# Keeping the first weight sums of a Strassen-like down projection on chip, and 512-column units in the output projection

## The chip, the cores and the metric

The kernel runs on one core of a Trainium2 chip. The metric is device time in microseconds (us) of one execution; a lower time is better. Engines are named as in the profile: PE (TensorE matmul), PEld (its weight loads), DVE (VectorE), ACT (ScalarE), POOL (GpSimd), SP (SyncE, which here only issues transfers). A name with a q behind it, as SPq, is that engine's sequencer.

## The reference, cut to what matters

Two layers, each run for 1024 prompt rows and 64 sample rows (1088 tokens, width 1024). The change touches two products in each layer:

```
xp = xp + concat([mix_p, mem_out_p]) @ w_out[i]        # w_out: 1024 x 1024
...
up   = rms_norm(x) @ w_up                              # 2 x 2816 columns
conv = cb + sum(cw[j] * ext[:, j:j + T] for j in range(3))
out  = (silu(conv[..., :D_FF]) * conv[..., D_FF:]) @ w_down   # w_down: 2816 x 1024
x = x + out
```

Everything is float32. The kernel makes each float32 product from three matmuls of split operands (high part and low part).

## The kernel before, in words

**Output projection** (`pe_out_unit`, `dve_out_unit`). The weight w_out is worked through in 4 units of 256 columns, all 8 row blocks of K at once. `load_cols` brings a unit to `w_raw`, ACT makes its high part `w_hi`, DVE its low part `w_lo` (2048 elements in a partition), one unit ahead of PE. For each of 9 token tiles PE runs 8 blocks of K by 3 matmuls (`mm3`, 256 columns; the tile of 64 sample rows holds the high and low rows side by side and takes 8 x 2), so a unit has 8 x 24 + 16 = 208 matmuls. DVE adds the sums from the accumulator banks into the residual `x`, tile by tile; three banks are in use (CB). For the tile of sample rows it makes two adds one behind the other. Between the third and the fourth unit PE makes some transposes (`pe_past`) that DVE copies (`dve_past`), and PE begins the feed-forward part only when DVE has made its last add.

**Down projection.** It follows the feed-forward units and is a Strassen-Winograd scheme: 7 products (n = 0 to 6) of 11 steps each (KH), so steps s = 0 to 76 with n = s // 11 and k = s % 11. A step takes one 128-row block of w_down or of a sum of such blocks, 512 columns wide, and one block of the gated rows (`gt`) or of a sum of them. ACT makes the high parts (`gh`, `dh`), DVE the low parts (`gl`, `dl`), and PE runs 4 x 3 matmuls of 512 columns. In products 0, 1, 5 and 6 it runs 2 more for the sample rows. The split operands go round a ring of 5 (DRING), so ACT starts step s only after PE has ended step s - 5. SP loads the block of step s into `d_raw` (and `d_two`), a ring of 4 each, when DVE has ended step s - 4.

The order on DVE in one step is written out by hand: `dve_step(s)` first makes the weight sum of step s + 1 (`dve_sum_step`), then `gl` and `dl` of step s, and in some steps a sum of gated rows (`dve_t2_step`, 11 of them from step 23 to step 38).

The weight sums of four products matter here:

- Product 2 (DN_S1, steps 22 to 32): S1 = A01 + A11. Two blocks are loaded, DVE writes the sum over `d_two`, and POOL stores it to the DRAM buffer `wd_s1`.
- Product 3 (DN_S2, steps 33 to 43): S2 = S1 - A00. A00 and the stored S1 are loaded, and POOL stores S2 to `wd_s2`.
- Product 4 (DN_S4, steps 44 to 54): A10 - S2, with S2 loaded back from `wd_s2`.
- Product 5 (DN_S3, steps 55 to 65): a sum of two loaded blocks.

SP's load into a place of the ring from step 26 to step 47 first waits until POOL's store from that place has landed (`wd_st`). POOL comes to these stores behind its 22 loads of gated rows, and keeps two stores under way.

**Drains.** When a product is done, `dve_drain` adds its four banks into `x`, in DVE's order before steps 14, 25, 36, 47, 58 and 69; the seventh comes at the end. `x` itself was stored to DRAM (`kept_f`) before the feed-forward part, whose buffers lie in its place, and comes back in the down projection: tiles 4 to 7, first halves, at steps 11 to 14; tiles 0 to 3 in whole rows (512 KB each) at steps 24, 26, 28 and 30; tiles 4 to 7, second halves, from step 56. A drain waits for the part of `x` that it adds to (`x_ld`).

Of the kernel before, what the change touches and what calls it, by code (L numbers as in the profile page):

```python
# [19 lines left out]
F32 = mybir.dt.float32  # L20
# [6 lines left out]
P = 128  # L27
D = 1024
# [44 lines left out]
def build(nc, A, O, scratch):  # L73
    es = ExitStack()
    with es:
# [291 lines left out]
        proj = scratch  # L367
        kept = nc.dram_tensor("kept_x", (NTOK, D), F32, kind="Internal").ap()
        kept_f = [nc.dram_tensor(f"kept_f{l}", (NTOK, D), F32, kind="Internal").ap() for l in (0, 1)]
        wd_s1 = [nc.dram_tensor(f"wd_s1_{l}", (KH * P, 512), F32, kind="Internal").ap() for l in (0, 1)]  # L370
        wd_s2 = [nc.dram_tensor(f"wd_s2_{l}", (KH * P, 512), F32, kind="Internal").ap() for l in (0, 1)]
        gated = [nc.dram_tensor(f"gated{l}", (DFF, NTOK), F32, kind="Internal").ap() for l in (0, 1)]

# [25 lines left out]
        def load_cols(sp, n, w, c0):  # L399
            v = w[:, bass.ds(c0, UW)].rearrange("(k p) f -> p k f", p=P)  # L400
            load_unit(sp, n, v[:, 0:4, :], v[:, 4:8, :], w_raw[:, 0:4, :], w_raw[:, 4:8, :])

        def split_hi(act, n, par):
            act.wait_ge(wr_ld, 32 * n + 32)
# [1458 lines left out]
        def pe_out_unit(pe, u, n, par, un):  # L1863
            pe.wait_ge(w_ok, n + 1)
            for t in range(NT):
                pe.wait_ge(out_ev, un * 9 + (t + 1))
                for k in range(KT):
                    if t == NPT:
                        last = mm2(pe, ps[:, t % CB, 0:UW], act_hi[:, k, SEQ:NTOK + NS],
                                   w_hi[:, par, k, :], w_lo[:, par, k, :], k == 0, k == KT - 1)  # L1870
                    else:
                        last = mm3(pe, ps[:, t % CB, 0:UW], act_hi[:, k, tok_cols(t)], act_lo[:, k, tok_cols(t)],
                                   w_hi[:, par, k, :], w_lo[:, par, k, :], k == 0, k == KT - 1)
                last.then_inc(w_used if t == NT - 1 else out_mm, 1)

        def dve_out_unit(dve, c, l, u, n, par, un):
            if u + 1 < OUT_U:
                split_lo(dve, n + 1, 1 - par)
            else:
                dve_first(dve, l)  # L1880
            for t in range(NT):
                if l and t in (0, 6):

                    dve.wait_ge(x_ld[3 + t // 6], 48)
                elif l == 0 and t in (0, 4, 6):
                    dve.wait_ge(x_ld[max(0, t // 2 - 1)], 48 if t == 6 else 32)
                if t == NT - 1:
                    dve.wait_ge(w_used, n + 1)
                else:
                    dve.wait_ge(out_mm, un * 8 + (t + 1))  # L1890
                xs = x[0:ROWS[t], t, bass.ds(u * UW, UW)]
                if t == NPT:
                    dve.tensor_tensor(xs, xs, ps[0:NS, t % CB, 0:UW], ALU.add).then_inc(row_sum, 1)
                    dve.wait_ge(row_sum, out_sum0[l] + u + 1)
                    dve.tensor_tensor(xs, xs, ps[NS:P, t % CB, 0:UW], ALU.add).then_inc(out_ev, 1)
                else:
                    dve.tensor_tensor(xs, xs, ps[:, t % CB, 0:UW], ALU.add).then_inc(out_ev, 1)
                if u == OUT_U - 1 and t == 6:
                    dve_diags(dve, c, GROUPS[0])

# [303 lines left out]
        def stored(l, s):  # L2204

            def count(n):
                return sum(1 for q in range(DN_S1 * KH, n) if q % 2 == s % 2)
            return 16 * (l * count((DN_S2 + 1) * KH) + count(s + 1))

        def loads_of(s):  # L2210
            return 1 if s // KH == DN_T4 else 2

        def landed(l, s):

# [20 lines left out]
            return gt[k + KH if n in (0, 6) else k][:, SEQ:NTOK]  # L2235

        def b_right(s):
            return (d_two if DN_S1 <= s // KH <= DN_S3 else d_raw)[s % 4][:, :]

        def act_step(act, l, s):  # L2240
            n, k = step(s)
# [22 lines left out]
        def dve_sum_step(dve, l, s):  # L2264
            n, k = step(s)
            dve.wait_ge(wd_ld[s % 4], landed(l, s))
            raw, two = d_raw[s % 4][:, :], d_two[s % 4][:, :]
            if n > DN_S2:
                dve.wait_ge(st_lo, NSTEP * l + s - 2)
            if n == DN_T4:  # L2270
                dve.tensor_tensor(gt[k + KH][:, LATE], gt[k + KH][:, LATE], gt[k][:, EARLY], ALU.subtract).then_inc(st_sum, 1)
                return
            if n == DN_S3:
                dve.tensor_tensor(gt[k][:, LATE], gt[k][:, LATE], gt[k][:, EARLY], ALU.subtract)
            if n == DN_S1:
                dve.tensor_tensor(two, raw, two, ALU.add).then_inc(st_sum, 1)
            elif n == DN_S4:
                dve.tensor_tensor(two, raw, two, ALU.subtract).then_inc(st_sum, 1)
            else:
                dve.tensor_tensor(two, two, raw, ALU.subtract).then_inc(st_sum, 1)  # L2280
# [33 lines left out]
        def pe_step(pe, l, s):  # L2314
# [48 lines left out]
            if DN_X[n] is not None and k == 0:  # L2363
                sample_rows().then_inc(st_pe, 1)

        DN_C = [[(4, 0)], [(4, 0)], [(0, 512)], [(0, 0)], [(0, 0)], [(0, 512)], [(4, 512)]]

        def dve_drain(dve, l, n):
            E = ND * l + DN_AT[n]
            if n == 0:  # L2370
                dve.wait_ge(x_ld[2], 48 + 80 * (l + 1))
            elif n == 2:
                dve.wait_ge(x_ld[0], 32 + 64 * (l + 1))
            elif n == 6:
                dve.wait_ge(x_ld[1], 32 + 64 * (l + 1))
            if n:
                dve.wait_ge(dn_ev, E)
            done = 0
            if DN_X[n] is not None:
                dve.wait_ge(dn_mm, E + 1)  # L2380
                bank = DN_X[n]
                halves = [(0,), (0, 512), None, None, None, (512,), (512,)][n]
                row = dn_sum0[l] + (0, 1, 0, 0, 0, 3, 4)[n]
                for h, c0 in enumerate(halves):
                    xs = x[0:NS, NPT, c0:c0 + 512]
                    dve.tensor_tensor(xs, xs, ps[0:NS, bank, :], ALU.add).then_inc(row_sum, 1)
                for h, c0 in enumerate(halves):
                    xs = x[0:NS, NPT, c0:c0 + 512]
                    dve.wait_ge(row_sum, row + h + 1)
                    last = dve.tensor_tensor(xs, xs, ps[NS:P, bank, :], ALU.add)  # L2390
                last.then_inc(dn_ev, 1)
                done = 1
            for b in range(4):
                dve.wait_ge(dn_mm, E + done + b + 1)
                for t0, c0 in DN_C[n]:
                    xs = x[:, t0 + b, c0:c0 + 512]
                    last = dve.tensor_tensor(xs, xs, ps[:, DN_HI[n] + b, :], ALU.add)
                last.then_inc(dn_ev, 1)
# [4 lines left out]
        def sp_ffn(sp, l):  # L2403
# [19 lines left out]
            for s in range(NSTEP):  # L2423
# [8 lines left out]
                    sp.dma_start(gt[q][:, 512:NTOK], gated[l][r * P:(r + 1) * P, 512:NTOK]).then_inc(wd_ld[s % 4], 16)  # L2432
                if s < 4:
                    sp.wait_ge(wa_l, NP * U1 + 7)
                if DN_S1 * KH + 4 <= s < (DN_S2 + 1) * KH + 4:
                    sp.wait_ge(wd_st[s % 2], stored(l, s - 4))
                if n == 0:
                    put(s, d_raw, block(1, 0, k))
# [4 lines left out]
                    put(s, d_two, block(1, 1, k))  # L2443
                elif n == DN_S2:
                    put(s, d_raw, block(0, 0, k))
                    sp.wait_ge(wd_st[(s - KH) % 2], stored(l, s - KH))
                    put(s, d_two, wd_s1[l][k * P:(k + 1) * P, :])
                elif n == DN_S3:
                    put(s, d_raw, block(0, 0, k))
                    put(s, d_two, block(0, 1, k))  # L2450
# [23 lines left out]
        def pool_ffn(pool, l):  # L2474
# [9 lines left out]
            for n in range(NFT):  # L2484
# [17 lines left out]
        def pe_ffn(pe, c, l):  # L2502
# [78 lines left out]
        def dve_ffn(dve, c, l):  # L2581
# [81 lines left out]
            dve_step(dve, l, 4)  # L2663
            dve_gate(dve, U, False)
            for s in range(5, NSTEP):
                if s % KH == 3 and s > KH:
                    dve_drain(dve, l, s // KH - 1)
                dve_step(dve, l, s)
            if l == 0:
                dve_mem_diag(dve, c, 1)  # L2670
# [56 lines left out]
        def _(sp):  # L2727
# [11 lines left out]
            for l in (0, 1):  # L2739
# [12 lines left out]
                load_cols(sp, out0[l], A["w_out"][l], 0)  # L2752
                if l:
                    sp_att(sp)

# [1 line left out]
                else:  # L2757
                    sp_x_again(sp)
                for u in range(1, OUT_U):
                    load_cols(sp, out0[l] + u, A["w_out"][l], u * UW)  # L2760
                    if l and u == 1:
                        sp_x_rest(sp)
                    elif u == 1:
# [184 lines left out]
```

## Time and profile before

| | |
|---|---|
| median of 3 runs | 2794.13 us (2787.39 to 2796.33) |
| the profiled execution | 2799.0 us, of which 2797.4 us are its span |
| PE busy | 2671.3 us, 95% of the span |
| DVE, ACT, POOL busy | 1813.0, 1342.4, 142.0 us |
| output projections | about 317 to 421 us and 1952 to 2057 us |
| down projections | about 914 to 1152 us and 2550 to 2790 us |

The profiled execution is one run; its rows carry times from the start of the span. Matmuls overlap in the pipeline, so the duration of one row is longer than the distance from its start to the next start; the distance is what a matmul costs in a stream. A gap in brackets is idle time of the engine before the row, with what ended it.

### The profile page before, as it was taken

The page shows a single profiled execution, that of the slowest core. Times are in us where ns is not written, and L with a number is a line of the kernel's source. Part 1 is how long each engine was busy: PE and PEld are TensorE (multiplying, and loading weights), DVE is VectorE, ACT ScalarE, POOL GpSimd, SP SyncE. Part 2 cuts the span into 40 slices and gives each one's busy share as a digit, 9 for nine tenths or more (in the row PEclk, how much of TensorE's full clock was granted, in tenths as well). Part 3 has the DMA queues.
Part 4 walks back from the last instruction along what each step waited for, and adds up shares of the span by engine and source line. Part 5 has one row for each costly group of instructions (what it writes and reads, how often), then busy time and mean ns, then how long its engine had stood idle before and what let it go on. Part 6 is the DMA issues. An engine that isn't in the chain of part 4 may idle for free.

```text
span 2797.4 us, 58520 instructions
## 1 busy us (share of the span) xinstructions
PE 2671.3 (95%) x23168; PEld 2421.9 (87%) x23168; DVE 1813.0 (65%) x2988; ACT 1342.4 (48%) x2520; POOL 142.0 (5%) x248
## 2 busy tenths in 40 slices
PE   7999998999999999899998999998989999999998
PEld 6998898999999878799997666666989999998777
DVE  4334328888888778633105777775259888887786
ACT  5363216555454434624225777775065554554343
POOL 0000000000000120000111000000000000000210
PEclk9999999999999999999999999999999999999999
DMA  4122212222222886322457777767122222226874
GB/s 151 59 69 70 80 51 73 84 70 77 80 72 76 295 280 202 111 87 90 135 151 237 248 248 242 242 222 253 48 80 70 84 69 77 83 70 200 286 246 139
DMA packets 244835, 385.06 MB, mean 138 GB/s; under 512 B 16200, under 2 KB 144734, under 8 KB 244652
## 3 DMA queue, kind: packets, MB, share of 16 engines
q1 hardware_dynamic: 209776, 283.10, 31.6%
q0 software_dynamic: 25536, 90.69, 9.3%
q10 hardware_dynamic: 9340, 8.66, 1.0%
q8 instruction: 136, 2.23, 0.3%
q14 instruction: 47, 0.39, 0.0%
HBM read 309.74 MB, written 72.64 MB: 137 GB/s over the span
## 4 chain that ended last, share of the span: by engine, by line
PE 76%; DVE 7%; DMA 6%; issue 5%; ACT 5%; SPq 0%; POOL 0%; ACTq 0%; DVEq 0%; POOLq 0%
PE ps L416 19%; PE ps L417 19%; PE ps L418 19%; PE ps L1394 2%; PE ps L1314 2%; PE ps L1386 2%; PE ps L1326 2%; PE ps L1412 2%; PE ps L1358 2%; DMA wd_s<-d_two 1%; DMA d_two<-wd_s 1%; PE ps L425 1%; PE ps L426 1%; DMA d_two<-in_w_down_dram 1%; PE ps L542 1%
## 5 line engine op out<-in xcount | busy, mean ns | idle before, releaser
L416 PE MATMUL ps<-w_hi,act_hi 128*128 128x256 f32 x1600 | 460.2, 288 | 6.1 <-ACT v_all L769 1.7
L418 PE MATMUL ps<-w_hi,act_lo 128*128 128x256 f32 x1600 | 453.3, 283 | 0.0
L417 PE MATMUL ps<-w_lo,act_hi 128*128 128x256 f32 x1600 | 453.2, 283 | 0.0
L416 PE MATMUL ps<-t_hi,wa_hi 128*128 128x272 f32 x1408 | 405.9, 288 | 2.1 <-DVE up_u L2119 1.3
L417 PE MATMUL ps<-t_lo,wa_hi 128*128 128x272 f32 x1408 | 405.6, 288 | 0.0
L418 PE MATMUL ps<-t_hi,wa_lo 128*128 128x272 f32 x1408 | 404.3, 287 | 0.0
L416 PEld LDWEIGHTS ps<-w_hi,act_hi 128*128 128x128 f32 x1600 | 304.6, 190 | 16.5 <-issue 9.7
L416 PE MATMUL ps<-b_hi,wa_hi 128*128 128x272 f32 x1056 | 306.8, 291 | 11.5 <-ACT b_sum L1965 7.5
L417 PE MATMUL ps<-b_lo,wa_hi 128*128 128x272 f32 x1056 | 306.3, 290 | 0.0
L417 PEld LDWEIGHTS ps<-w_lo,act_hi 128*128 128x128 f32 x1600 | 305.7, 191 | 0.0
L418 PEld LDWEIGHTS ps<-w_hi,act_lo 128*128 128x128 f32 x1600 | 305.3, 191 | 0.0
L418 PE MATMUL ps<-b_hi,wa_lo 128*128 128x272 f32 x1056 | 305.1, 289 | 0.0
L416 PEld LDWEIGHTS ps<-t_hi,wa_hi 128*128 128x128 f32 x1408 | 265.3, 188 | 3.6 <-DVE up_u L2119 1.7
L418 PEld LDWEIGHTS ps<-t_hi,wa_lo 128*128 128x128 f32 x1408 | 265.0, 188 | 0.0
L417 PEld LDWEIGHTS ps<-t_lo,wa_hi 128*128 128x128 f32 x1408 | 264.9, 188 | 0.0
L416 PE MATMUL ps<-dh,gh 128*128 128x512 f32 x616 | 242.2, 393 | 11.3 <-DVE dl L2307 9.4
L417 PE MATMUL ps<-dl,gh 128*128 128x512 f32 x616 | 240.0, 390 | 0.0
L418 PE MATMUL ps<-dh,gl 128*128 128x512 f32 x616 | 239.9, 389 | 0.0
L2022 ACT ACTIVATE wa_hi<-w_raw 128x512 fp32r<-128x512 f32 x176 | 110.3, 630 | 234.2 <-PE ps L418 169.8
L2257 ACT ACTIVATE gh<-gt 128x512 fp32r<-128x512 f32 x154 | 97.2, 631 | 240.1 <-DMA d_raw<-in_w_down_dram 45.7
L416 PEld LDWEIGHTS ps<-b_hi,wa_hi 128*128 128x128 f32 x1056 | 201.0, 190 | 13.0 <-ACT b_sum L1965 7.8
L417 PEld LDWEIGHTS ps<-b_lo,wa_hi 128*128 128x128 f32 x1056 | 200.8, 190 | 0.0
(365 smaller groups left out, 5372.8 us busy)
## 6 DMA issues: line engine op xcount, KB each, us to landing
pk_raw<-in_cache_sb_k_dram SPq DMA_DIRECT2D x128, 384.0 KB, 3.7
w_raw<-in_w_up_dram SPq DMA_DIRECT2D x88, 512.0 KB, 4.8
d_raw<-in_w_down_dram SPq DMA_DIRECT2D x154, 256.0 KB, 3.4
gated<-g_out POOLq DMA_DIRECT2D x44, 544.0 KB, 3.0
gt<-gated SPq DMA_DIRECT2D x44, 288.0 KB, 4.7
pv_hi<-in_cache_sb_v_dram SPq DMA_DIRECT2D x32, 384.0 KB, 4.1
pv_lo<-in_cache_sb_v_dram SPq DMA_DIRECT2D x32, 384.0 KB, 4.1
pv_raw<-in_cache_sb_v_dram SPq DMA_DIRECT2D x32, 384.0 KB, 4.7
```

The lines of the kernel that those rows point to most:

```text
L416: pe.matmul(out, ahi, bhi, start=first, stop=False, **kw)
L417: pe.matmul(out, ahi, blo, start=False, stop=False, **kw)
L418: return pe.matmul(out, alo, bhi, start=False, stop=last, **kw)
L425: pe.matmul(out, hl, bhi, start=first, stop=False)
L1314: last = pe.transpose(ps[:, bank, (2 * u + j) * P:(2 * u + j + 1) * P], pk_raw[:, 2 * (G % 2) + j, a * P:(a + 1) * P], ident[:, :])
L1326: last = pe.matmul(ps[32 * j:32 * j + 32, 5, 0:2 * P], qb[:, b, 2 * j + r, :], k_t[:, 2 * j + r, :], start=(r == 0), stop=(r == 1), skip_g ...
L1358: last = pe.matmul(ps[32 * c:32 * c + NQ, 6, e * HD:(e + 1) * HD], a_t[:, G % 2, j, h * NQ:(h + 1) * NQ], pv_ring[G % 4][:, j, h * HD:(h + ...
L1386: pe.matmul(ps[:, 3 + h, 0:n], q_t[rows, t * P:(t + 1) * P], kk_t[rows, k0:k0 + n], start=True, stop=True).then_inc(bp_z, 1)
L1394: last = pe.transpose(ps[:, bank, j * P:(j + 1) * P], bp_s[:, h, u % 2, k0 + j * P:k0 + (j + 1) * P], ident[:, :])
L1412: last = pe.matmul(ps[rows, 7, (t % 4) * P:(t % 4 + 1) * P], sb_v[i % 2][:, k0 + j, rows], bp_at[:, (W_BEFORE[u] + c) % 2, h, j * P:(j + 1 ...
L2022: act.activation(wa_hi[i][:, :, :], W_FROM[i], ACT.Copy).then_inc(wa_h, 1)
L2257: act.activation(gh[e][:, :], a_left(s), ACT.Copy)
```

## The change

- In product 2 the sum goes into one of 11 blocks of 128 x 512 of the place of `x` (`s1_block`), not over `d_two`; product 2 reads it there. It is no longer stored, and product 3 no longer loads it: DVE makes S2 from the block and A00 and writes it to `d_two`. The store of S2 stays.
- SP's wait for a store, from step 26 to 47, is left only for steps 44 to 47; DVE waits instead, from the fifth step of product 3 on, that the store of four steps before has landed.
- Tiles 0 to 3 of `x` come back later, in halves: the second halves at steps 37 to 40, the first halves at steps 43 to 46, with waits of SP on the sums that read the place. The drain of product 2 goes from step 36 to step 41, that of product 3 stays at step 47 and waits for the first halves.
- An output-projection unit is now 512 columns by half of K (4 blocks): units 0 and 1 are the two halves of K for the first 512 columns, 2 and 3 for the others. There are still 4 units, of 8 x 12 + 8 = 104 matmuls of 512 columns, and each add of DVE is 512 wide.

```diff
-        wd_s1 = [nc.dram_tensor(f"wd_s1_{l}", (KH * P, 512), F32, kind="Internal").ap() for l in (0, 1)]
+        def load_out(sp, l, u):
+            kh, nh = u % 2, u // 2
+            v = A["w_out"][l][512 * kh:512 * kh + 512, 512 * nh:512 * nh + 512].rearrange("(k p) f -> p k f", p=P)
+            dst = w_raw[:, :, :].rearrange("p (a b) f -> p a (b f)", b=2)
+            load_unit(sp, out0[l] + u, v[:, 0:2, :], v[:, 2:4, :], dst[:, 0:2, :], dst[:, 2:4, :])
+        def wide(w, par):
+            return w[:, par].rearrange("p (a b) f -> p a (b f)", b=2)
...
-                for k in range(KT):
+                for k in range(HK):
+                    q = HK * (u % 2) + k
                     if t == NPT:
-                        last = mm2(pe, ps[:, t % CB, 0:UW], act_hi[:, k, SEQ:NTOK + NS],
-                                   w_hi[:, par, k, :], w_lo[:, par, k, :], k == 0, k == KT - 1)
+                        last = mm2(pe, ps[:, t % CB, :], act_hi[:, q, SEQ:NTOK + NS],
+                                   wide(w_hi, par)[:, k, :], wide(w_lo, par)[:, k, :], k == 0, k == HK - 1)
...
-                xs = x[0:ROWS[t], t, bass.ds(u * UW, UW)]
+                xs = x[0:ROWS[t], t, 512 * (u // 2):512 * (u // 2) + 512]
...
+        def s1_block(k):
+            t, c0 = (k, 512) if k < 4 else (k - 4, 0) if k < 8 else (k - 4, 512)
+            return x[:, t, c0:c0 + 512]
...
             if n == DN_S1:
-                dve.tensor_tensor(two, raw, two, ALU.add).then_inc(st_sum, 1)
+                if k == 0:
+                    dve.wait_ge(g_st, 16 * NFT * (l + 1))
+                dve.tensor_tensor(s1_block(k), raw, two, ALU.add).then_inc(st_sum, 1)
+            elif n == DN_S2:
+                if k >= 4:
+                    dve.wait_ge(wd_st[s % 2], stored(l, s - 4))
+                dve.tensor_tensor(two, s1_block(k), raw, ALU.subtract).then_inc(st_sum, 1)
...
+        DRAIN_AT = [14, 25, 41, 47, 58, 69]
...
-                if DN_S1 * KH + 4 <= s < (DN_S2 + 1) * KH + 4:
+                if (DN_S2 + 1) * KH <= s < (DN_S2 + 1) * KH + 4:
                     sp.wait_ge(wd_st[s % 2], stored(l, s - 4))
...
                 elif n == DN_S2:
                     put(s, d_raw, block(0, 0, k))
-                    sp.wait_ge(wd_st[(s - KH) % 2], stored(l, s - KH))
-                    put(s, d_two, wd_s1[l][k * P:(k + 1) * P, :])
...
-                elif 24 <= s < 32 and s % 2 == 0:
-                    t = (s - 24) // 2
-                    sp.dma_start(x[:, t, :], kept_f[l][t * P:(t + 1) * P, :]).then_inc(x_ld[0], 16)
+                elif 37 <= s < 41:
+                    t = s - 37
+                    sp.wait_ge(st_sum, 5 * KH * l + sums_to(DN_S2 * KH + t))
+                    sp.dma_start(x[:, t, 512:D], kept_f[l][t * P:(t + 1) * P, 512:D]).then_inc(x_ld[0], 16)
+                elif 43 <= s < 47:
+                    t = s - 43
+                    if t == 0:
+                        sp.wait_ge(x_ld[0], 32 + 128 * l + 64)
+                    sp.wait_ge(st_sum, 5 * KH * l + sums_to(DN_S2 * KH + 4 + t))
+                    sp.dma_start(x[:, t, 0:512], kept_f[l][t * P:(t + 1) * P, 0:512]).then_inc(x_ld[0], 16)
...
-            for s in range(DN_S1 * KH, (DN_S2 + 1) * KH):
+            for s in range(DN_S2 * KH, (DN_S2 + 1) * KH):
...
-                dst = wd_s1 if n == DN_S1 else wd_s2
-                if s >= DN_S1 * KH + 2:
+                if s >= DN_S2 * KH + 2:
                     pool.wait_ge(wd_st[s % 2], stored(l, s - 2))
-                pool.dma_start(dst[l][k * P:(k + 1) * P, :], d_two[s % 4][:, :]).then_inc(wd_st[s % 2], 16)
+                pool.dma_start(wd_s2[l][k * P:(k + 1) * P, :], d_two[s % 4][:, :]).then_inc(wd_st[s % 2], 16)
```

## Rows read from the trace of the kernel before

**Rows 1.** The page's first lines: span; busy time, share, instructions.

```profile
span 2797.4 us, 58520 instructions
PE 2671.3 (95%) x23168; PEld 2421.9 (87%) x23168; DVE 1813.0 (65%) x2988; ACT 1342.4 (48%) x2520; POOL 142.0 (5%) x248
```

**Rows 2.** Busy time by stretch: both layers' output and down projections.

```profile
core 0: us, PE busy (x) PEld busy (x) DVE busy (x) ACT busy (x) POOL busy (x), PEclk, DMA share, GB/s
317.00:421.10 104.10, 101.71 (x832) 100.88 (x831) 26.77 (x57) 15.64 (x23) 3.77 (x7) 0.97 0.21 70
913.90:1152.50 238.60, 233.45 (x1021) 189.73 (x1020) 183.84 (x338) 105.22 (x215) 28.00 (x52) 1.00 0.70 229
...
2549.50:2790.20 240.70, 233.79 (x1021) 189.40 (x1019) 183.08 (x332) 97.95 (x203) 28.00 (x52) 1.00 0.71 232
```

**Rows 3.** Groups by line of PE, first down projection (count behind x).

```profile
L416 PE MATMUL ps<-dh,gh 128*128 128x512 f32 x308 | 121.0, 393 | 4.4 <-DVE dl L2307 4.1
...
L425 PE MATMUL ps<-dh,gs 128*128 128x512 f32 x44 | 17.3, 394 | 0.8 <-DVE x L2397 0.8
```

**Rows 4.** Timeline of ACT in product 6: starts of two steps, three apart.

```profile
1127.37 0.63 ACT L2257 ACTIVATE gh<-gt 128x512 fp32r<-128x512 f32 x1 [1.87 <-PE ps L418]
...
1136.89 0.63 ACT L2257 ACTIVATE gh<-gt 128x512 fp32r<-128x512 f32 x1 [1.87 <-issue]
```

**Rows 5.** Timeline of DVE: the second tile's add in two successive output units.

```profile
347.57 0.42 DVE L1897 TENSOR_TENSOR x<-x,ps 128x256 f32<-128x256 f32 x1 [0.93 <-PE ps L418]
...
372.18 0.42 DVE L1897 TENSOR_TENSOR x<-x,ps 128x256 f32<-128x256 f32 x1 [0.93 <-PE ps L418]
```

**Rows 6.** Waits of PE in the two down projections: us, times, longest.

```profile
PE ps L416 <- DVE dl L2307: 4.1, 6, 1.4
...
PE ps L416 <- DVE dl L2307: 5.3, 6, 1.8
```

**Rows 7.** Timelines of PEld and PE: stalls in products 2, 2, 3, then 1.

```profile
984.83 0.19 PEld L416 LDWEIGHTS ps<-dh,gh 128*128 128x128 f32 x1 [0.53 <-issue]
...
997.57 0.50 PE L416 MATMUL ps<-dh,gh 128*128 128x512 f32 x1 [1.15 <-DVE dl L2307]
...
1028.88 0.50 PE L416 MATMUL ps<-dh,gh 128*128 128x512 f32 x1 [1.45 <-DVE dl L2307]
...
2588.07 0.50 PE L416 MATMUL ps<-dh,gh 128*128 128x512 f32 x1 [1.42 <-DVE x L2390]
```

**Rows 8.** Timeline of DVE: sums, a step's parts, and a drain.

```profile
991.43 0.69 DVE L2276 TENSOR_TENSOR d_two<-d_raw,d_two 128x512 f32<-128x512 f32 x1 [4.21 <-DMA d_two<-in_w_down_dram]
...
1005.49 0.68 DVE L2304 TENSOR_TENSOR gl<-gt,gh 128x512 fp32r<-128x512 f32 x1
1006.09 0.69 DVE L2307 TENSOR_TENSOR dl<-d_two,dh 128x512 fp32r<-128x512 f32 x1
...
1024.55 2.47 DVE L2397 TENSOR_TENSOR x<-x,ps 128x512 f32<-128x512 f32 x4
```

**Rows 9.** The chain that ended last, first down projection: start, us, what.

```profile
983.52 3.44 DMA wd_s<-d_two
...
988.81 6.79 DMA d_two<-in_w_down_dram
```

**Rows 10.** DMA issue: KB, us to landing; then all transfers of wd_s.

```profile
d_two<-in_w_down_dram SPq DMA_DIRECT2D x44, 256.0 KB, 4.8
...
DMA to landing us min/median/max: 2.3/4.8/6.9
```

**Rows 11.** Timelines of DVE and PE: sample adds, PE's next start.

```profile
2055.75 0.41 DVE L1893 TENSOR_TENSOR x<-x,ps 64x256 f32<-64x256 f32 x1 [1.47 <-PE ps L426]
...
2056.68 0.49 PE L1948 MATMUL ps<-diag,x 128*128 128x128 f32 x2 [0.96 <-DVE x L1895]
...
982.11 1.28 DVE L2386 TENSOR_TENSOR x<-x,ps 64x512 f32<-64x512 f32 x2 [0.56 <-PE ps L426]
```

**Rows 12.** All waits of PE: who waited for whom; us, times, longest.

```profile
PE ps L1922 <- DVE past_t L1927: 2.9, 4, 1.2
```

More of the change, by code:

```diff
@@ L1866, in pe_out_unit @@
                 pe.wait_ge(out_ev, un * 9 + (t + 1))
-                for k in range(KT):
+                for k in range(HK):
+                    q = HK * (u % 2) + k
                     if t == NPT:
-                        last = mm2(pe, ps[:, t % CB, 0:UW], act_hi[:, k, SEQ:NTOK + NS],
-                                   w_hi[:, par, k, :], w_lo[:, par, k, :], k == 0, k == KT - 1)
-                    else:
-                        last = mm3(pe, ps[:, t % CB, 0:UW], act_hi[:, k, tok_cols(t)], act_lo[:, k, tok_cols(t)],
-                                   w_hi[:, par, k, :], w_lo[:, par, k, :], k == 0, k == KT - 1)
+                        last = mm2(pe, ps[:, t % CB, :], act_hi[:, q, SEQ:NTOK + NS],
+                                   wide(w_hi, par)[:, k, :], wide(w_lo, par)[:, k, :], k == 0, k == HK - 1)
+                    else:
+                        last = mm3(pe, ps[:, t % CB, :], act_hi[:, q, tok_cols(t)], act_lo[:, q, tok_cols(t)],
+                                   wide(w_hi, par)[:, k, :], wide(w_lo, par)[:, k, :], k == 0, k == HK - 1)
                 last.then_inc(w_used if t == NT - 1 else out_mm, 1)
@@ L1890, in dve_out_unit @@
                     dve.wait_ge(out_mm, un * 8 + (t + 1))
-                xs = x[0:ROWS[t], t, bass.ds(u * UW, UW)]
+                xs = x[0:ROWS[t], t, 512 * (u // 2):512 * (u // 2) + 512]
                 if t == NPT:
-                    dve.tensor_tensor(xs, xs, ps[0:NS, t % CB, 0:UW], ALU.add).then_inc(row_sum, 1)
+                    dve.tensor_tensor(xs, xs, ps[0:NS, t % CB, :], ALU.add).then_inc(row_sum, 1)
                     dve.wait_ge(row_sum, out_sum0[l] + u + 1)
-                    dve.tensor_tensor(xs, xs, ps[NS:P, t % CB, 0:UW], ALU.add).then_inc(out_ev, 1)
+                    dve.tensor_tensor(xs, xs, ps[NS:P, t % CB, :], ALU.add).then_inc(out_ev, 1)
                 else:
-                    dve.tensor_tensor(xs, xs, ps[:, t % CB, 0:UW], ALU.add).then_inc(out_ev, 1)
+                    dve.tensor_tensor(xs, xs, ps[:, t % CB, :], ALU.add).then_inc(out_ev, 1)
                 if u == OUT_U - 1 and t == 6:
@@ L2206, in count @@
             def count(n):
-                return sum(1 for q in range(DN_S1 * KH, n) if q % 2 == s % 2)
+                return sum(1 for q in range(DN_S2 * KH, n) if q % 2 == s % 2)
             return 16 * (l * count((DN_S2 + 1) * KH) + count(s + 1))
         def loads_of(s):
-            return 1 if s // KH == DN_T4 else 2
+            return 1 if s // KH in (DN_S2, DN_T4) else 2
+        def s1_block(k):
+            t, c0 = (k, 512) if k < 4 else (k - 4, 0) if k < 8 else (k - 4, 512)
+            return x[:, t, c0:c0 + 512]
         def landed(l, s):
@@ L2237, in b_right @@
         def b_right(s):
-            return (d_two if DN_S1 <= s // KH <= DN_S3 else d_raw)[s % 4][:, :]
+            if s // KH == DN_S1:
+                return s1_block(s % KH)
+            return (d_two if DN_S2 <= s // KH <= DN_S3 else d_raw)[s % 4][:, :]
         def act_step(act, l, s):
@@ L2372, in dve_drain @@
             elif n == 2:
-                dve.wait_ge(x_ld[0], 32 + 64 * (l + 1))
+                dve.wait_ge(x_ld[0], 32 + 128 * l + 64)
+            elif n == 3:
+                dve.wait_ge(x_ld[0], 32 + 128 * (l + 1))
             elif n == 6:
@@ L2665, in dve_ffn @@
             for s in range(5, NSTEP):
-                if s % KH == 3 and s > KH:
-                    dve_drain(dve, l, s // KH - 1)
+                if s in DRAIN_AT:
+                    dve_drain(dve, l, DRAIN_AT.index(s))
                 dve_step(dve, l, s)
@@ L2750, in _ @@
                         load_cols(sp, in0[0] + n, win[0], u * UW)
-                load_cols(sp, out0[l], A["w_out"][l], 0)
+                load_out(sp, l, 0)
                 if l:
@@ L2759, in _ @@
                 for u in range(1, OUT_U):
-                    load_cols(sp, out0[l] + u, A["w_out"][l], u * UW)
+                    load_out(sp, l, u)
                     if l and u == 1:
```

## The prediction, made before the changed kernel was run

> **What bounds the kernel now.** I read the page's head first: PE is busy for 95% of a span of 2797.4 us, and no other engine is near that [rows 1]. So a gain must come from cheaper matmuls or from PE's stalls, and a transfer removed is worth only the stall it caused. Then the windows of the four stretches that the change touches [rows 2]: in the output projections the DMA engines are at a fifth and PE has hardly a gap; in the down projections they are at 0.70, and DVE too is busy for over three quarters. The third view is the groups by line, for the count [rows 3]: 3 x 308 + 2 x 44 = 1012 matmuls of 512 columns in one down projection. What one costs in a stream I take from the starts of ACT, which there waits for PE: 1136.89 - 1127.37 = 9.52 us for three steps of 14, so 0.2267 us [rows 4]. Hence a down projection without a stall takes 1012 x 0.2267 = 229.4 us; the other 9 records in the window are small, and I put 1 us for them. It takes 238.6 and 240.7 us [rows 2]. **PE loses 8.2 us in the first and 10.3 us in the second.** The waits name about half of this as idle, nearly all of it for DVE's low parts `dl` [rows 6]; the rest is the slow restart behind each gap.
>
> Why is `dl` late? The chain of waits answers for the first steps of product 2: a store to wd_s of 3.44 us, then a load of `d_two` of 6.79 us [rows 9]. SP's load for step 26 could go out when DVE has ended step 22, but waits for POOL's store of the sum of step 22, and POOL issues that at 983.52 only, behind its loads of gated rows. So DVE, which had ended its drain, sits idle for 4.21 us before the sum at 991.43 [rows 8], and PE overtakes it: stalls at 997.57 and on [rows 7]. From there DVE has no lead, and each late load, and the drain of 2.47 us before step 36 [rows 8], goes straight to PE (1.45 us at 1028.88 [rows 7]).
>
> **Part 1: S1 on chip.** Removed for each layer: 11 stores and 11 loads of 256 KB, of POOL and SP, none of which PE waits for by itself. What counts is the load behind the store.
> - The wait in front of steps 26 to 43 goes. The load of step 26 can leave as soon as DVE ends step 22, which it did before the store went out, and the 4.21 us of idle DVE go.
> - DVE's own work is unchanged: one sum, `gl` and `dl`, at 0.60 us each (1006.09 - 1005.49 [rows 8]), 1.81 us, or 2.41 us with a sum of gated rows. PE needs 12 x 0.2267 = 2.72 us. So once the load is no limit DVE gains 0.3 to 0.9 us in each step until the ring of 5 is full, some 3 steps or 8 us ahead.
> - A load is issued three steps before it is used, so its limit is (landing + 1.8)/3 per step: 2.2 us at the median landing of 4.8 [rows 10], 2.9 us at the 6.79 us of the crowded stretch [rows 9]. The first is under PE's 2.72 us, the second over it. Product 2 now loads 512 KB a step without a store and without x's 512 KB every second step; product 3 loads half of that. I take the median.
> - Not removed: the drain of product 1 that PE waits for at the start of product 2 (0.53 us at 984.83, the same drain in each layer [rows 7]), and in the second layer the stall at 2588.07 in product 1 (1.42 us idle [rows 7], some 1.7 with its slow restart). So 8.2 - 0.5 = 7.7 and 10.3 - 2.2 = 8.1 us can go: **at most 15.8 us**. The bound on the other side is nothing.
>
> **Part 2: the moved drain, the later x, DVE's new wait.** The drain before step 41 takes the same 2.47 us, hidden by the 8 us of lead; without the lead it costs PE what it cost at step 36. What is queued behind it and behind DVE's new wait is `dl`, for which PE waits. The halves of x leave SP at steps 37 to 40, when DVE has ended steps 33 to 36; from step 36 to the drain are four steps, at least 7.2 us of DVE, more than a usual landing. Their waits on sums are met by then, so the loads of w_down behind them on SP aren't held. The new wait asks for a store issued four sums earlier, at least 7.2 us; a store lands in 4.8 us, at worst 6.9 [rows 10], plus some 0.5 us of POOL. Cost of both: nothing while they hold, up to some 2 us of DVE's lead where they don't. Steps 44 to 47 keep SP's wait for a store and may land late by 2 to 3 us: inside the lead.
> For all this together I keep back 2.5 us of the 15.8: one late load or drain of the usual 1 to 1.5 us for each layer. **Down projections: -13.3 us.**
>
> **Part 3: units of 512 columns.** A unit took 372.18 - 347.57 = 24.61 us for 208 matmuls, 0.1183 us each [rows 5]. Two of 256 columns cost 0.2366, one of 512 in the down projection 0.2267 [rows 4]: 10 ns less for each pair. New unit: 104 x 0.2267 = 23.57 us. Eight units save 1.04 us each, **-8.3 us**.
> The Trainium skill weighs against this size: "TensorE: Matmul & The Clock Gate", section on the back-to-back issue gap, gives a warm gap of columns over 2.4 GHz plus a fixed 2.5 ns, so that only 2.5 ns go with a pair, about 2 us in all by an estimate from its figures. The trace disagrees: the fixed part read off the rows is 10 ns.
> Wider adds cost something. For the sample rows PE's next start is 0.93 us behind the start of the first of two adds (2056.68 - 2055.75); two adds of 512 columns take 1.28 us [rows 11], some 0.4 more, to which I add 0.1 us for the later end of a wider matmul. PE stands behind that pair at the end of each layer's projection (0.96 us idle before 2056.68 [rows 11]) and again where the copies of `pe_past` follow unit 3's adds (2.9 us in all [rows 12]): 4 x 0.55 = **+2.2 us**. If something hid them it would be 0. The other adds, 0.2 us longer, lie under a tile's 2.7 us of PE. The loads, the split and the order of SP are the same size as before and one unit ahead of need.
>
> **Sum.** -13.3 - 8.3 + 2.2 = -19.4 us. The profiled execution took 2799.0 us (2797.4 of span), 4.9 above the median of the runs; from 2799.0 it would be 2779.6, and from the median 2794.13 it is 2774.7. I give 2775.
>
> **Rivals.**
> 1. *The stalls go only by half* (chance 0.18). Product 2 still loads 512 KB a step, and if landing stays near 6.4 us a step needs 2.73 us, so DVE never gets its lead and the drains at 41 and 47 reach PE. For it: the DMA engines were full there. Against: a good third of the bytes leaves the stretch. Then -8 - 6.1 = -14: 2780.
> 2. *Only the projections gain* (0.07): the drain, the x halves and the late first loads of product 4 take as much as the stores did. -6.1: 2788.
> 3. *A 512-column matmul costs in the output projection what two of 256 do* (0.08), because the 10 ns belong to how the operands lie and not to each matmul: -13.3 + 2.2 = -11.1: 2783. The page above points this way, by its estimate 2 us better.
> 4. *Slower* (0.04). POOL's stores pace DVE: two are under way, so a step of product 3 takes half of landing plus 0.5 us. At 4.8 us that is 2.65, under PE's 2.72; at 6.9 it is 3.7, which over the seven waiting steps loses 6.9 us and eats the lead of 8. It decides from about 9.5 us of landing, where each layer loses some 16 - 8 us net and the drain behind it 2.5: 2 x 10 less the 6.1 of the projections, and no gain elsewhere: 2808. No row shows a store that slow.
> The forecast itself (0.63): both parts as worked out.
>
> **Numbers.** A difference under 0.3% (8.4 us) is about what a measurement of this kernel can't tell from none, so "faster" is below 2785.7. Forecast, rivals 1 and 3 lie there, 0.89 together, less some 0.02 for their slow ends; rival 2 is "same", with those ends: 0.09; slower 0.04. Range: the best case is -15.8 - 8.3 = -24.1, 2770, less 6 us, since the lowest run shown lies 6.7 under the median: 2764. Above it reaches past rivals 1 and 3 to the time of rival 2, 2788; what lies beyond is rival 4 and the slow half of rival 2.
>
> **What the profile after would show.** The unit of the output projection at 23.6 us; no wait of PE for `dl` in products 2 and 3, DVE's sums there without idle time before them, and ACT waiting for PE instead of for transfers; down projections of about 232 and 234 us; adds of the sample rows of 0.65 us with PE idle for 1.4 us behind them. Wrong would show as: idle DVE before the sum of product 3 that ends with a store, a drain at step 41 that waits for x, landings of `d_two` over 6 us in product 2, or matmul starts over 0.23 us apart in the new units.

## The result and the profile after

| | before | after |
|---|---|---|
| median of 10 runs each | 2793.36 us (2787.39 to 2797.94) | 2779.31 us (2775.16 to 2787.85) |
| ratio, 95% interval | | 0.995, 0.9938 to 0.9963 |
| the profiled execution | 2799.0 us | 2777.42 us |

The change makes the kernel 14.0 us (0.5%) faster; the forecast was 2775 us. The two profiled executions differ by more, 21.6 us, because that of before lies 5.6 us above its median here and that of after 1.9 us below. The runs of after follow their mean granted clock: 2775 to 2778 us at 0.988 and 0.989, 2781 to 2783 at 0.986, 2787 to 2788 at 0.983 and 0.984.

The page's first lines and the chain's shares by engine, after:

```profile
span 2775.8 us, 56780 instructions
PE 2659.2 (96%) x22336; PEld 2379.3 (86%) x22336; DVE 1836.6 (66%) x2988; ACT 1339.4 (48%) x2520; POOL 130.0 (5%) x226
...
PE 85%; DVE 6%; ACT 5%; DMA 2%; issue 1%; SPq 0%; ACTq 0%; DVEq 0%; POOL 0%
```

PE is at 96% of the span and holds 85% of the chain that ended last; it runs 832 matmuls fewer, and POOL 22 instructions, its stores of S1. The windows of the four stretches after, from the first matmul to the last, columns as in [rows 2]:

```profile
core 0: us, PE busy (x) PEld busy (x) DVE busy (x) ACT busy (x) POOL busy (x), PEclk, DMA share, GB/s
315.90:417.30 101.40, 99.39 (x422) 79.95 (x422) 35.95 (x53) 16.56 (x21) 4.70 (x8) 0.98 0.20 69
911.70:1142.80 231.10, 230.52 (x1020) 190.15 (x1020) 184.40 (x337) 103.83 (x215) 22.06 (x41) 1.00 0.65 212
1938.50:2042.60 104.10, 102.08 (x422) 81.87 (x422) 35.85 (x54) 16.99 (x22) 4.71 (x8) 0.95 0.23 76
2537.00:2768.20 231.20, 230.49 (x1020) 190.14 (x1019) 182.78 (x329) 95.20 (x200) 22.05 (x41) 1.00 0.65 216
```

**The down projections** went from 238.6 and 240.7 us to 231.1 and 231.2. Measured alike in both traces, from the first start of a `dh,gh` matmul to the last, they went from 237.93 and 240.00 us to 230.75 and 230.87: 16.3 us less. PE's waits there, one row for each layer, and the only ones:

```profile
PE ps L425 <- DVE x L2416: 0.4, 1, 0.4
...
PE ps L425 <- DVE x L2416: 0.6, 1, 0.6
```

The waits for `dl` of [rows 6] are gone. DVE in product 3, after, shows why:

```profile
1014.05 0.69 DVE L2299 TENSOR_TENSOR d_two<-x,d_raw 128x512 f32<-128x512 f32 x1
1014.96 0.69 DVE L2327 TENSOR_TENSOR gl<-gt,gh 128x512 fp32r<-128x512 f32 x1 [0.22 <-ACT dh L2279]
1015.57 0.69 DVE L2330 TENSOR_TENSOR dl<-d_two,dh 128x512 fp32r<-128x512 f32 x1
...
1024.33 2.48 DVE L2423 TENSOR_TENSOR x<-x,ps 128x512 f32<-128x512 f32 x4
1026.72 0.69 DVE L2299 TENSOR_TENSOR d_two<-x,d_raw 128x512 f32<-128x512 f32 x1
```

DVE waits only for ACT, and ACT for a free place of the ring, so for PE. The drain at step 41 (1024.33) takes its 2.48 us, and PE has no wait behind it among the two rows above.

**The output projections** gained little. From the first matmul of the projection to the first of the feed-forward part they take 125.7 and 128.4 us, against 128.3 and 128.2 before: 2.4 us less in both layers together. The second tile's add of DVE in two successive units of the second layer, after, as [rows 5] of before:

```profile
1949.96 0.69 DVE L1907 TENSOR_TENSOR x<-x,ps 128x512 f32<-128x512 f32 x1 [1.53 <-PE ps L427]
...
1974.03 0.69 DVE L1907 TENSOR_TENSOR x<-x,ps 128x512 f32<-128x512 f32 x1 [2.10 <-PE ps L427]
```

A unit takes 1974.03 - 1949.96 = 24.07 us, not the 23.57 forecast: 24.07 / 104 = 0.2314 us for a matmul of 512 columns. Eight units give 8 x 0.54 = 4.3 us. The waits behind the wider adds give back 2.1 of them; all waits of PE, after, the two rows concerned:

```profile
PE ps L1932 <- DVE past_t L1937: 3.9, 4, 1.7
PE ps L1958 <- DVE x L1905: 3.0, 2, 1.5
```

The first was 2.9 [rows 12], the second 1.9 in the same view of before. The rest of the 21.6 us between the two executions (about 2.9) lies in stretches without an edit.

### The profile page after: what moved, and what is told of

It is laid out like the page before. It is cut to its first block, busy times and chain, and to the rows that moved or that the text cites. A ratio compares the mean times of both kernels' runs of the same rounds, so it can differ in the third digit from the quotient of the medians.

```text
span 2775.8 us, 56780 instructions
## 1 busy us (share of the span) xinstructions
PE 2659.2 (96%) x22336; PEld 2379.3 (86%) x22336; DVE 1836.6 (66%) x2988; ACT 1339.4 (48%) x2520; POOL 130.0 (5%) x226
## 4 chain that ended last, share of the span: by engine, by line
PE 85%; DVE 6%; ACT 5%; DMA 2%; issue 1%; SPq 0%; ACTq 0%; DVEq 0%; POOL 0%
PE ps L425 22%; PE ps L426 21%; PE ps L427 21%; PE ps L1403 2%; PE ps L1323 2%; PE ps L1395 2%; PE ps L1335 2%; PE ps L1421 2%; PE ps L1367 2%; PE ps L434 1%; PE ps L435 1%; PE ps L551 1%; DMA d_raw<-in_w_down_dram 1%; ACT k_t L1477 1%; DVE t_lo L1997 1%
## 5 line engine op out<-in xcount | busy, mean ns | idle before, releaser
L425 PE MATMUL ps<-w_hi,act_hi 128*128 128x256 f32 (+1 forms) x1344 | 416.5, 310 | 6.2 <-ACT v_all L778 1.7
L427 PE MATMUL ps<-w_hi,act_lo 128*128 128x256 f32 (+1 forms) x1344 | 409.6, 305 | 0.0
L426 PE MATMUL ps<-w_lo,act_hi 128*128 128x256 f32 (+1 forms) x1344 | 409.5, 305 | 0.0
L425 PEld LDWEIGHTS ps<-w_hi,act_hi 128*128 128x128 f32 x1344 | 255.2, 190 | 27.9 <-issue 9.8
L427 PEld LDWEIGHTS ps<-w_hi,act_lo 128*128 128x128 f32 x1344 | 255.2, 190 | 11.8
L426 PEld LDWEIGHTS ps<-w_lo,act_hi 128*128 128x128 f32 x1344 | 255.4, 190 | 11.5
```

Of the source, the lines that this page charges most:

```text
L425: pe.matmul(out, ahi, bhi, start=first, stop=False, **kw)
L426: pe.matmul(out, ahi, blo, start=False, stop=False, **kw)
L427: return pe.matmul(out, alo, bhi, start=False, stop=last, **kw)
```

## The experiments

All times are medians, each ratio is against runs of before on the same chip. The stretches are those of `dh,gh` matmuls, layer by layer, in the profiled execution.

| run | down stretches, us | median, us | ratio, 95% interval |
|---|---|---|---|
| before | 237.93, 240.00 | 2793.36 | |
| after | 230.75, 230.87 | 2779.31 | 0.995 (0.9938 to 0.9963) |
| e1 down part only | 230.46, 231.98 | 2780.88 | 0.9957 (0.9944 to 0.9969) |
| e2 output part only | 238.17, 239.33 | 2792.50 | 0.9998 (0.9988 to 1.0009) |
| e3 row pitch 1152, 1088 | 230.38, 230.82 | 2781.11 | 0.9958 (0.9945 to 0.9971) |
| e4 old waits in product 2 | 230.17, 230.22 | 2782.06 | 0.9962 (0.9949 to 0.9974) |
| e5 before, x late | 235.90, 237.02 | 2792.88 | 0.9999 (0.9984 to 1.0014) |
| e6 bytes in product 2 | 231.04, 233.30 | 2779.59 | 0.9952 (0.9940 to 0.9965) |
| e7 e4 and early copies of x | 234.69, 233.71 | 2788.71 | 0.9988 (0.9973 to 1.0003) |
| e8 row pitch 1156, 1092 | 231.08, 231.19 | 2781.05 (one run) | |
| e9 all old waits | 232.40, 230.57 | 2778.66 | 0.9946 (0.9928 to 0.9965) |
| e10 bytes in product 3 | 231.31, 230.52 | 2781.21 | 0.9948 (0.9928 to 0.9969) |
| e11 e9 and e10 together | 234.00, 232.71 | 2783.63 | 0.9962 (0.9950 to 0.9975) |
| e12 second load in product 3 | 229.98, 230.34 | 2782.95 | 0.9962 (0.9945 to 0.9979) |

### The two parts apart

**e1**, the changed kernel with the output units of before, and **e2**, before with the output units of after:

```diff
-                for k in range(HK):
+                for k in range(KT):
...
-                load_out(sp, l, 0)
+                load_cols(sp, out0[l], A["w_out"][l], 0)
```

> Only the down-projection part of the change; the output projection is as before. Theory A (stores held up the loads of product 2 and took DVE's lead): all the stalls of PE in products 2 to 4 go, down projections of about 231 us from first to last matmul instead of 238 and 240, together about 16 us less than before (ratio about 0.994). Rival: the projections carry half of the measured 14 us, then this one gains 7 to 8 us (ratio 0.997).

> Only the units of 512 columns; the down projection is as before. The forecast had 6 us less than before. The profile of the changed kernel says 24.07 us for a unit instead of 24.61 and half a microsecond more at each of four waits for wider adds: about 2 us less, ratio 0.999, hardly to be told from no change. Rival: no gain at all or a loss, since the wider adds lengthen PE's pauses and the half clock behind them.

e1 is 12.8 us below before, with stretches about as long as those of after; e2 is 1.2 us below, inside its interval. The two add up to the 14.0 us of the whole. So the gain is the down projection's, and the units of 512 columns are worth nothing that these runs can tell.

### Why a 512-column matmul costs more here

**e3** moves where the rows of `act_hi` and `act_lo`, the operands of the projections, begin:

```diff
-PH, PL = 1158, 1090
+PH, PL = 1152, 1088
```

> The changed kernel with rows of act_hi and act_lo 1152 and 1088 elements long instead of 1158 and 1090, so that each block of the stationary operand begins at a multiple of 64 bytes, as the blocks of the down projection do. Theory P (a matmul whose stationary operand begins elsewhere costs 4 to 5 ns more): 512-column matmuls of the output projection at 227 ns instead of 231, a unit at 23.6 us, 256-column ones of the input projections at 113 to 114 ns instead of 118; some 4 us from the output and 13 us from the input projections, 15 to 17 us less than the changed kernel. Rival (the extra 4 to 5 ns belong to the moving operand or to the banks): same pace and time as the changed kernel.

DVE's adds of two successive units in e3, the same tile of both:

```profile
1959.41 0.69 DVE L1907 TENSOR_TENSOR x<-x,ps 128x512 f32<-128x512 f32 x1 [2.03 <-PE ps L427]
...
1982.98 0.69 DVE L1907 TENSOR_TENSOR x<-x,ps 128x512 f32<-128x512 f32 x1 [2.03 <-PE ps L427]
```

A unit now takes the 23.57 us of the forecast, and a matmul of 512 columns 226.8 ns, as in the down projection. But the 256-column matmuls of the other projections, which read the same operands, went from a mean of 118.5 ns between starts to 119.8, where the expectation had them faster. There are some 3500 of them: 3500 x 1.3 ns = 4.5 us lost against 832 x 4.7 ns = 3.9 us gained, and the time is not to be told from that of after. **e8** tried another pitch:

```diff
-PH, PL = 1158, 1090
+PH, PL = 1156, 1092
```

> The changed kernel with rows of act_hi and act_lo 1156 and 1092 elements long, so that blocks of the stationary operand begin at multiples of 16 bytes but mostly not of 64. If the pace of a 512-column matmul hangs on 16 bytes: 227 ns in the output projection; if on 64: 228 to 231 ns. 256-column ones: between the 118 ns of the changed kernel and the 120 ns at 64 bytes.

It gave 232.9 ns for 512 columns and 118.2 for 256, outside both expectations. The other runs with the pitches of after lie between 231.5 and 231.6 ns and between 118.5 and 118.6, so these differences are clear of noise. The weights `w_hi` and `w_lo` lie behind `act_lo`, so e3 moves them too, by 256 bytes; e8 leaves them where they were, and the pace changes all the same. So the pace depends on where the rows of `act_hi` and `act_lo` begin, by a rule that three pitches don't settle.

### Which part of the down edit takes the stalls away

**e4** puts back POOL's stores of product 2 and SP's waits for them in steps 26 to 32 into the changed kernel:

```diff
-                if (DN_S2 + 1) * KH <= s < (DN_S2 + 1) * KH + 4:
+                if DN_S1 * KH + 4 <= s < DN_S2 * KH or (DN_S2 + 1) * KH <= s < (DN_S2 + 1) * KH + 4:
                     sp.wait_ge(wd_st[s % 2], stored(l, s - 4))
...
-            for s in range(DN_S2 * KH, (DN_S2 + 1) * KH):
+            for s in range(DN_S1 * KH, (DN_S2 + 1) * KH):
```

> The changed kernel, in which POOL again stores a block of the size of S1 (here one of the two loaded blocks; nothing reads it) in each step of product 2, and SP's loads of steps 26 to 32 again wait for the store of four steps before. S1 itself stays on chip, x comes late, the drain stays at step 41. Theory A: DVE idles again some 4 us before the sum of step 26 and PE stalls in product 2, 3 to 5 us for each layer, 6 to 10 us more than the changed kernel. Rival B (the crowd of transfers was the cause, and most of it is gone here too): under 2 us more. Rival C (the place of the drain): no change.

Nothing is lost: 230.2 us in both layers, so theory A fell. The wait is there (SP's load for step 26 leaves at 979.93, as soon as the store of 976.65 has landed). The load behind it is no quicker than in before (4.3 us, against 4.0 from its issue at 987.39 to the sum at 991.43), but it leaves some 3 us earlier in the stretch, because POOL comes to its first store that much earlier; why it does isn't shown. DVE stands idle before the sum of step 26 for a quarter of the 4.21 us of [rows 8], and in the second layer for over half of it, without a stall of PE:

```profile
984.59 0.69 DVE L2296 TENSOR_TENSOR x<-d_raw,d_two 128x512 f32<-128x512 f32 x1 [1.09 <-DMA d_two<-in_w_down_dram]
...
2610.36 0.69 DVE L2296 TENSOR_TENSOR x<-d_raw,d_two 128x512 f32<-128x512 f32 x1 [2.63 <-DMA d_two<-in_w_down_dram]
```

**e5** is before with x back late, in halves, and the drain at step 41; S1 still goes through DRAM. **e6** is after with two copies of 256 KB between places of DRAM in each step of product 2, by POOL, for which nothing waits:

```diff
+                for j in (0, 1):
+                    pool.dma_start(junk_w[l][j][k * P:(k + 1) * P, :],
+                                   A["w_down"][l][k * P:(k + 1) * P, 512 * j:512 * j + 512]).then_inc(tl_out, 16)
```

> The kernel before, with one thing of the change alone: tiles 0 to 3 of x come back in halves at steps 37 to 40 and 43 to 46, and the drain of product 2 goes to step 41. S1 still goes to DRAM and back, with all waits. If the early loads of x were the cause of the lost lead (theory B1), PE's stalls in product 2 go and the down projections come to 232 to 234 us between first and last matmul, two thirds of the gain or more. If the round trip of S1 is the cause, its waits and its bytes in product 3 (theory C), product 3 stalls as before and they stay at 236 to 239 us.

> The changed kernel, with 512 KB more of transfers in each step of product 2 (two copies of 256 KB from DRAM to DRAM on POOL's queue, for which nothing waits), about as many bytes as the stores of S1 and the early loads of x that the change took out of this stretch. If bytes alone make the stalls (theory B), landings of d_two go to 6 us and more and PE stalls again, 3 us or more for each layer. If it takes a wait, the down projections stay within 1 us of 231 us.

e5 keeps 5.2 and 6.2 us of the 7.2 and 9.1 us that before loses over after, as theory C had it, so the early x, together with the place of the drain, makes only 2 to 3 us for a layer. In e6 the bytes alone cost 0.3 us in the first layer and 2.4 in the second. There PE waits in product 2 without any wait of SP, behind a load of `d_two` that takes 8.8 us to land:

```profile
PE ps L426 <- DVE dl L2331: 2.3, 2, 1.3
```

**e7** is e4 with SP's four copies of 512 KB at steps 24 to 30 as well, into a DRAM buffer:

```diff
+                elif 24 <= s < 32 and s % 2 == 0:
+                    t = (s - 24) // 2
+                    sp.dma_start(junk_x[l][t * P:(t + 1) * P, :], kept_f[l][t * P:(t + 1) * P, :]).then_inc(y_out, 16)
```

> The kernel of the run before with the old wait, and on top of it SP's four transfers of 512 KB at steps 24, 26, 28 and 30 (here copies from DRAM to DRAM in place of the loads of x). If wait and crowd together took the lead (theory D), DVE idles 3 us or more before the sum of step 26 and PE stalls 2 to 4 us in product 2 of each layer, none in product 3, where nothing waits for S1. If neither is enough without the load of S1 in product 3 (theory C), no stall.

The stalls of product 2 are back, the stretches 3.9 and 2.8 us longer than after, and product 3 has no stall, as theory D had it. The sum of step 26 in e7, then PE's waits for `dl` in its two down projections:

```profile
996.52 0.69 DVE L2297 TENSOR_TENSOR x<-d_raw,d_two 128x512 f32<-128x512 f32 x1 [4.63 <-DMA d_two<-in_w_down_dram]
```

```profile
PE ps L427 <- DVE dl L2331: 2.4, 4, 1.0
...
PE ps L427 <- DVE dl L2331: 2.5, 3, 1.0
```

So in the first layer it takes both, the wait and a crowd: alone they cost at most 0.3 us of the stretch there. In the second layer that isn't shown: the bytes of e6 cost, without any wait, nearly what both cost in e7. They are a crowd of another kind (POOL's copies in every step), and e7's own crowd without the wait was not run.

### The way of S1 through DRAM, in product 3

What e5 still loses, it loses mostly in products 3 and 4 (0.88 us of idle PE lies in product 2 of the second layer, 0.3 and 0.8 us in product 1). Follow one place of the ring in e5, from the sum of step 33 to that of step 37: DVE, POOL's issues, SP's issues, and last SP's waits from 1010 to 1045 us.

```profile
1015.88 0.69 DVE L2280 TENSOR_TENSOR d_two<-d_two,d_raw 128x512 f32<-128x512 f32 x1 [1.44 <-DMA d_two<-wd_s]
...
1027.51 0.69 DVE L2280 TENSOR_TENSOR d_two<-d_two,d_raw 128x512 f32<-128x512 f32 x1 [0.77 <-DMA d_two<-wd_s]
```

```profile
1016.87 0.54 POOL L2507 DMA_DIRECT2D wd_s<-d_two  x1 [2.79 <-DVE d_two L2280]
```

```profile
1021.85 0.33 SPq L2424 DMA_DIRECT2D d_raw<-in_w_down_dram  x1
1022.22 0.43 SPq L2424 DMA_DIRECT2D d_two<-wd_s  x1
```

```profile
SPq L2439 <- DMA wd_s<-d_two: 21.4, 12, 2.7
```

The sum starts at 1015.88; its store leaves at 1016.87; SP waits for it (21.4 of these 35 us) and issues the loads of step 37 at 1021.85 and 1022.22; the block of S1 lands for the sum at 1027.51, for which DVE has been idle. That is 11.63 us round a ring of four places, **2.91 us for a step, where PE needs 2.72.** No compute engine is full in this loop; it is the time of the store plus the time of the load, divided by the depth of the ring. The DMA engines are 92% busy from 1010 to 1045 us, but e12 below has them at 93% there, moves more (320 GB/s against 303) and loses nothing, so their bandwidth alone doesn't make the stalls. Four runs take its parts one by one, all from the changed kernel, whose sum takes S1 from the chip. **e9** has all of SP's old waits, with POOL's stores of product 2; **e10** a copy of 256 KB by SP in each step of product 3; **e11** both; in **e12** the copy of e10 counts as a load of its step, so that DVE's sum waits until it has landed:

```diff
-                if (DN_S2 + 1) * KH <= s < (DN_S2 + 1) * KH + 4:
+                if DN_S1 * KH + 4 <= s < (DN_S2 + 1) * KH + 4:
                     sp.wait_ge(wd_st[s % 2], stored(l, s - 4))
...
+                    sp.dma_start(junk_s[l][k * P:(k + 1) * P, :], block(1, 1, k)).then_inc(y_out, 16)
...
-            return 1 if s // KH in (DN_S2, DN_T4) else 2
+            return 1 if s // KH == DN_T4 else 2
...
+                    sp.dma_start(junk_s[l][k * P:(k + 1) * P, :], block(1, 1, k)).then_inc(wd_ld[s % 4], 16)
```

> The changed kernel, but SP's loads wait for POOL's stores as before at all steps from 26 to 47: POOL also stores a block of 256 KB in every step of product 2, and in product 3 each load of A00 waits for the store of four steps before; S1 is not loaded back. Asked: which part of the way of S1 through DRAM makes products 3 and 4 stall when x comes late. Theory W (SP's waits for the stores): down stretches of about 236 and 237 us, stalls behind `dl` from about 1029 to 1064 us, time near 2789 us. Theory B (the bytes) and theory L (DVE's sum needs a block that comes back late): about 231 us each, 2780 us.

> The changed kernel, but SP issues a copy of 256 KB between two places of DRAM in each step of product 3, where the load of S1 stood; nothing waits for it but the end of the kernel. Theory B (the bytes on SP's queue delay the loads of A00 and A10): down stretches of about 236 us, time near 2789 us. Theories W and L: about 231 us, 2780 us.

> The waits and stores of the kernel with all store waits, and the copies of product 3 as well; DVE's sum still takes S1 from the chip. If neither part alone stalls but both do (as in product 2): down stretches of about 236 us, near 2789 us. Theory L (only the need for the block that comes back): 231 us, 2780 us.

> The changed kernel with the copy of 256 KB in each step of product 3, as in the run with the bytes alone, but the copy counts as a load of its step: DVE's sum waits until it has landed, as it waited for S1. No wait of SP for a store. Theory L (what costs is that a step of product 3 needs a second block that lands late): down stretches of 234 to 237 us, DVE idle before its sums for the copy, stalls behind `dl`, near 2787 us. If the need costs only together with SP's waits for the stores: 231 us, 2780 us.

All three single theories fell. The waits alone cost 1.7 us in one layer and nothing in the other, the bytes alone 0.6 and nothing, and the second load alone nothing. DVE's waits in e12 from 1010 to 1043 us, the last row the one in question (the first belongs to product 4):

```profile
DVE d_two L2302 <- DMA d_two<-wd_s: 3.7, 2, 2.6
DVE gl L2328 <- ACT dh L2280: 1.7, 5, 0.7
DVE d_two L2300 <- DMA junk_s<-in_w_down_dram: 0.5, 1, 0.5
```

Without the wait for the store SP issues the load as soon as the place is free, and a landing of 5 us is covered. e11, wait and bytes, brings back 3.3 and 1.8 us of e5's 5.2 and 6.2. DVE's pace tells the runs apart: from the `dl` of step 33 to that of step 43 a step takes 2.95 and 2.85 us in e5, 2.90 and 2.99 in before, 2.87 and 2.85 in e11, 2.65 and 2.48 in e9, and 2.72 in e12 and after, where PE sets it. What is not shown by a run of its own is the rest of e5's loss: the second load behind the wait, as in the loop above, is argued from its rows.

## Why the prediction was right, point by point

**What bounds the kernel: right.** PE is at 96% of the span, the down projections lost time mostly to `dl` (9.4 of the 11.6 us that PE's waits there name), and a stretch almost without stalls takes 231 us, where 230.4 was worked out from 0.2267 us a matmul.

**Part 1, direction right, size somewhat small, cause only in part.** The stalls went wholly: 16.3 us in the profiled pair, where 13.3 was given and 15.8 "at most". The bound was half a us short; the stall of product 1 in the second layer, counted as not removed at 1.42 us [rows 7], is 0.6 after. The step that failed is "From there DVE has no lead", which put the stalls of products 2 and 3 down to the late load at step 26. e4 has that wait and loses nothing, e7 has the late load and no stall in product 3, and in the first layer of e9 the sum of step 26 comes as late as in before (77.7 us behind the first matmul of the stretch, against 77.5) and PE stalls nowhere in product 2:

```profile
992.85 0.69 DVE L2296 TENSOR_TENSOR x<-d_raw,d_two 128x512 f32<-128x512 f32 x1 [4.03 <-DMA d_two<-in_w_down_dram]
```

What it said of the drain holds: the longest stall of product 3 stands behind it, at step 36 in before (1.45 us) and at step 41 in e5 (1.18 us). But what leaves DVE without lead there is not step 26. In its place e5 shows, in product 3, a loop that paces each step: sum, store, wait of SP, load, sum, round four places. e12 and e9 show that most of the loss goes with the wait or with the load; how the rest divides stays open, and so does product 2 of the second layer. The prediction's rows had parts of the loop, a store of 3.44 us and a load of 6.79 [rows 9], though for two places of the ring: the store is that of step 22, and the load lands at 988.81 + 6.79 = 995.60 for the sum of step 27, while that of step 26 took 4.0 us. The formula (landing + 1.8)/3 that the prediction used has no store in it, so it fits the kernel after and not the kernel before.

**Part 2: right.** The drain at step 41 is hidden, the halves of x hold up nothing, and DVE's new wait for a store ended no idle time in product 3. The 2.5 us kept back for it weren't needed.

**Part 3: the term that was mis-sized.** A 512-column matmul was priced at 0.2267 us, from the down projection; in the output projection it took 0.2314, so the units gave 4.3 us, not 8.3. Rival 3 (the 10 ns belong to how the operands lie) was half right: e3 shows that the operand's place decides, and in the place where it lies a pair saves 5.5 ns, not 10. The price of the wider adds was right: +2.2 forecast, +2.1 in the waits of PE (1.0 for `past_t`, 1.1 before the feed-forward part).

The Trainium skill, "TensorE: Matmul & The Clock Gate", section on the back-to-back issue gap, gives columns over 2.4 GHz plus a fixed 2.5 ns for the warm gap of isolated matmuls, and about 131 ns for one of 512 columns in a stream of weight loads and matmuls. The trace agrees with neither: 512 columns would take 215.8 ns by the first, and took 226.8 ns in the down projection and 231.5 in the output projection.

**The sum.** The four stretches gained 16.3 + 2.4 = 18.7 us in the profiled pair, beside 19.4 forecast; the medians differ by 14.0, with an interval of 10.3 to 17.3 us, so the forecast gain lies above it. That the sum of the stretches came so close is in part luck: two wrong terms nearly cancel (3.0 us too little in the down projections, 4.0 too much in the units). Why the runs show some 5 us less than the stretches stays open: one profiled execution stands for each kernel, and the runs of one kernel lie up to 13 us apart.

## What to carry to other kernels

When a buffer makes a round trip through memory and its ring place waits for the store, add the whole loop (work, store, wait, load) and divide by the depth of the ring: that, not the share of any engine, is the pace to set against the matmuls of a step. Here, with x late, taking out the waits (e12) or the second load (e9) was nearly enough, so look for the part that is cheapest to take out. A matmul's price read in one stage holds for another only if its operands lie alike there; price it in the stage where it will run.

## What the hardware showed unexpectedly

- **Where an operand begins changes the pace of a matmul, and not alike for all widths.** With row pitches of 1158 and 1090 elements: 231.5 ns for 512 columns, 118.5 for 256. With 1152 and 1088: 226.8 and 119.8. With 1156 and 1092: 232.9 and 118.2. All are means between starts at full granted clock.
- **The projection starts at half clock.** The second layer's first output unit comes behind small matmuls with gaps. PE's rows there, after:

```profile
1943.41 0.63 PE L427 MATMUL ps<-w_hi,act_lo 128*128 128x512 f32 x1
1943.84 0.63 PE L425 MATMUL ps<-w_hi,act_hi 128*128 128x512 f32 x1
...
1944.67 0.39 PE L427 MATMUL ps<-w_hi,act_lo 128*128 128x512 f32 x1
1944.90 0.39 PE L425 MATMUL ps<-w_hi,act_hi 128*128 128x512 f32 x1
```

The starts are 0.43 us apart and then 0.23; the granted clock is 0.50 of full speed from 1938.6 to 1943.8 (1.2 of 2.4 GHz) and 1.00 from 1945 on. In before 63 matmuls of 256 columns in the two output projections ran so, in after 27 of 512: some 6.0 and 5.3 us lost (63 x 94.5 ns, 27 x 195.5 ns). Behind the transposes of `pe_past` in the first layer it happened before (0.67 mean clock from 393.4 to 396.6 us) and not after (1.00 from 393.1 to 397.0), which moves a stretch by 1.4 to 1.6 us. The edit may have a part in it: in before, e1 and e5, which have the old units, it happened behind `pe_past` in both layers, and in the eleven executions with the new units at 6 of 22 places.
